# Half of the SSM output projection in three fp32r products each, with the heads' bias folded into the masks: one decode step of a hybrid decoder layer

**Profile.** The page is one execution under the profiler, slowest core; times in us unless marked ns, Lnnn a source line. Parts: engine busy times, 40 slices in busy tenths (PEclk is TensorE's granted clock), DMA queues, the critical chain, the costliest instruction groups (busy, mean ns, idle before and its releaser), DMA issues.

```text
span 1369.6 us, 24671 instructions
## 1 busy us (share of the span) xinstructions
PE 1311.7 (96%) x10197; PEld 650.5 (47%) x10197; DVE 567.6 (41%) x890; ACT 291.3 (21%) x597; POOL 169.0 (12%) x232
## 2 busy tenths in 40 slices
PE   9998999999999999999999999999999999999996
PEld 7997899977764333333333333333333322333322
DVE  5988999878336422132213221112222122222114
ACT  6768665643201100000000000000000000000002
POOL 1005873404000100000000000000000000000000
PEclk9999999999999999999999999999999999999998
DMA  9998998999998999999999999999999999999994
GB/s 269 343 385 252 367 371 281 383 354 382 415 365 346 389 424 428 424 429 425 430 427 427 428 427 428 424 429 424 428 427 428 428 428 426 426 429 426 430 425 191
DMA packets 113637, 539.93 MB, mean 394 GB/s; under 512 B 12901, under 2 KB 76501, under 8 KB 80773
## 3 DMA queue, kind: packets, MB, share of 16 engines
q1 hardware_dynamic: 103866, 524.91, 94.8%
q10 hardware_dynamic: 8448, 9.83, 2.2%
q0 software_dynamic: 1264, 4.35, 0.9%
HBM read 522.69 MB, written 60.56 MB: 426 GB/s over the span
## 4 chain that ended last, share of the span: by engine, by line
PE 64%; DMA 26%; DVE 4%; ACT 3%; issue 1%; POOL 1%; SPq 1%; ACTq 0%; POOLq 0%; DVEq 0%
PE psum L2327 21%; DMA wnat<-in_w_down_dram 10%; PE psum L2350 10%; DMA wmx<-in_w_down_dram 8%; DMA whm<-in_w_down_dram 6%; PE psum L2313 5%; PE psum L1846 4%; PE psum L1847 4%; PE psum L1848 4%; PE psum L2048 3%; PE psum L2373 3%; PE psum L2179 2%; PE psum L2377 2%; DMA wraw<-in_w_in_dram 1%; PE psum L2358 1%
## 5 line engine op out<-in xcount | busy, mean ns | idle before, releaser
L1721 DVE STREAM_TRANSPOSE hturn<-psum 128x1024 f32<-128x1024 f32 x32 | 40.0, 1250 | 403.1 <-PE psum L2327 403.1
L1846 PE MATMUL psum<-xh,wh 128*128 128x264 f32 x592 | 173.7, 293 | 4.6 <-ACT zz L807 3.9
L1847 PE MATMUL psum<-xl,wh 128*128 128x264 f32 x592 | 168.9, 285 | 0.0
L1848 PE MATMUL psum<-xh,wlow 128*128 128x264 f32 x592 | 168.9, 285 | 0.0
L1075 ACT ACTIVATE sg<-hb 128x512 f32<-128x512 f32 x32 | 20.2, 631 | 523.5 <-DVE hb L1730 523.5
L2327 PE MATMUL psum<-wmh,xst 128*32 128x512 f32 x1056 | 118.6, 593 | 1.1 <-DVE xst L1687 0.8
L1846 PEld LDWEIGHTS psum<-xh,wh 128*128 128x128 f32 x592 | 112.8, 190 | 11.4 <-ACT zz L807 5.6
L740 POOL COPY gcol<-gm 128x3 f32 (+1 forms) x32 | 17.3, 541 | 810.6 <-DVE hb L1725 809.9
L1847 PEld LDWEIGHTS psum<-xl,wh 128*128 128x128 f32 x592 | 112.9, 191 | 1.4 <-issue 1.4
L1848 PEld LDWEIGHTS psum<-xh,wlow 128*128 128x128 f32 x592 | 112.3, 190 | 0.0
L2350 PE MATMUL psum<-wnat,hst 128*64 128x512 f32 x400 | 91.6, 598 | 13.9 <-DMA wnat<-in_w_down_dram 10.5
(11 more groups left out here) (449 smaller groups left out, 1710.8 us busy)
## 6 DMA issues: line engine op xcount, KB each, us to landing
wmh<-in_w_gate_up_dram SPq DMA_DIRECT2D x33, 2048.0 KB, 34.4
spare<-in_w_gate_up_dram SPq DMA_DIRECT2D x21, 2048.0 KB, 30.4
wnat<-in_w_gate_up_dram SPq DMA_DIRECT2D x20, 2048.0 KB, 36.8
wnat<-in_w_down_dram SPq DMA_DIRECT2D x20, 2048.0 KB, 34.6
wraw<-in_w_in_dram SPq DMA_DIRECT2D x37, 1024.0 KB, 9.9
out_dram<-in_cache_kv_w_dram SPq DMA_DIRECT2D x32, 1023.5 KB, 11.7
whm<-in_w_gate_up_dram SPq DMA_DIRECT2D x12, 2048.0 KB, 35.6
wmx<-in_w_gate_up_dram SPq DMA_DIRECT2D x11, 2048.0 KB, 37.0
```

Source lines behind the costliest of these rows:

```text
L1721: v.transpose(hturn[:, :].rearrange("p (f c i) -> p f c i", c=4, i=QW), psum[:, at:at + 2, :].rearrange("p h (f i c) -> p (h f) c i", c=4, ...
L1846: mm(out, hi[:, k, :], xh[:, k, :], start=(k == 0), stop=False)
L1847: mm(out, hi[:, k, :], xl[:, k, :], start=False, stop=False)
L1848: last = mm(out, lo[:, k, :], xh[:, k, :], start=False, stop=(k == KT - 1))
```

**Starting point.**

| | us |
|---|---|
| runs of the kernel before | 1373.94 median, 1371.09 to 1374.25 (3 runs) |
| the profiled execution, its own time | 1371.33 |
| its span, first to last instruction | 1369.6 |
| TensorE matmuls, busy | 1311.7 (96%) |
| VectorE, busy | 567.6 (41%) |
| ScalarE, busy | 291.3 (21%) |
| GpSimd, busy | 169.0 (12%) |
| DMA | 539.93 MB, mean 394 GB/s |
| mean granted TensorE clock | 0.991 of 2.4 GHz |

**Task.**

```python
proj = u @ w_in                                   # z, xbc, dt, q, k, v, gate_a, gate_b
y = (ssd_scan(...) + d_skip * xs) * silu(z)       # T x 2048, the Mamba-2 branch
branch_a = group_rms_norm(y, ssm_norm_g) @ w_out_ssm       # 2048 -> 1024
s = q . k / 8 - slopes[h] * distance ; s = where(valid, s, -inf)   # 12 heads, 3 dilations
p = exp(s - logsumexp(s)) ; o = p @ v ; o = merge of the 3 groups by softmax(logsumexp)
branch_b = o @ w_out_attn
mix = (sigmoid(gate_a) * branch_a + sigmoid(gate_b) * branch_b) @ w_out
x1 = layer_norm(ALPHA * x + mix)
x2 = layer_norm(ALPHA * x1 + moe_ffn(x1))         # top 4 of 32 experts, 12.6 MB of weights each
```

**Modification.** Parts 2, 3, 6, 7, 10, 11, 14 and 15 (the second half of the contraction for each pair of output tiles) are made of three fp32r products. For that ScalarE writes high copies of the weights of each such part into one of three buffers (`ssm_split`) and of `zz` groups 2 and 3 (`norm_split`); VectorE makes the lows (`ssm_low`, `norm_low`). The positions in the streams are in the diff. The bias of a head is no longer made: the masks hold -distance and -1e30, scores are scaled by 1/(8 slope), and the slope comes back as the scale of the exponential. The sample values are loaded by SyncE. Some buffers move, four expert places change their order, three semaphores are folded into shared ones, and part 8 goes ahead of the loop.

```diff
+            wsh = sb(high_ring, "wsh", [P, 2, CH // 2], F32R)
+        wsh2 = place(XB + 4224, "wsh2", [P, CH // 2], F32R)
+        zhi = place(XX - 128, "zhi", [P, ZT, T], F32R)
+        zlo = place(ZA, "zlo", [P, ZT, T], F32R)
...
+        SSM_SPLIT = (2, 3, 6, 7, 10, 11, 14, 15)
+        def ssm_high(n):
+            return (wsh[:, 0, :], wsh[:, 1, :], wsh2[:, :])[SSM_SPLIT.index(n) % 3]
+        SPLIT_ACT = ("w2", "w3", "z2", "z3", "w6", "w7", "w10", "w11", "w14", "w15")
+        SPLIT_DVE = ("z2", "w2", "z3", "w3", "w6", "w7", "w10", "w11", "w14", "w15")
...
-            return (whm[:, 0:2, :], wmh[:, 0:2, :], wmh[:, 2:4, :], wmx[:, :, :], None, wnat[:, 0:2, :], wnat[:, 2:4, :],
+            return (wmh[:, 0:2, :], wmh[:, 2:4, :], whm[:, 0:2, :], wmx[:, :, :], None, wnat[:, 0:2, :], wnat[:, 2:4, :],
... SyncE, behind block i
+                elif i == N_SSM:
+                    sp.wait_ge(S("qk_done"), TS)
+                    for gi in range(3):
+                        n, vc = cached(gi, 1)
+                        sp.dma_start(vsel[gi][0:n], vc).then_inc(S("vsel_in"), 16)
... ScalarE
+            def ssm_split(n):
+                native_ready(act, n // 2)
+                at = SSM_SPLIT.index(n)
+                if at == 2:
+                    act.wait_ge(*reached("rstd_ready"))
+                elif at > 2:
+                    ssm_used(act, SSM_SPLIT[at - 3])
+                a.activation(ssm_high(n), ssm_part(wnat, n), ACT.Copy).then_inc(S("high_done"), 1)
+            def norm_split(gi):
+                act.wait_ge(S("zz_ready"), gi + 1)
+                a.activation(zhi[:, 4 * gi:4 * gi + 4, :], zz[:, 4 * gi:4 * gi + 4, :], ACT.Copy).then_inc(S("high_done"), 1)
             slot(71)
+            ssm_split(2)
             slot(72)
+            ssm_split(3)
             slot(73)
+            act.wait_ge(S("pssm_out"), 16 * GROUPS)
             load_keys(2)
+            for gi in (2, 3):
+                norm_split(gi)
...
             for h in range(NH):
+                if h == 1:
+                    ssm_split(6)
+                elif h == 6:
+                    ssm_split(7)
+                elif h == 10:
+                    ssm_split(10)
                 act.wait_ge(S("amax_ready"), h + 1)
...
-            load_values(0)
-            load_values(1)
             act.wait_ge(S("aexp_done"), NH)
             a.activation(ast[:, 3, :, :], ast[:, 2, :, :], ACT.Ln).then_inc(stage("aln_done"), 1)
+            ssm_split(11)
             act.wait_ge(*reached("adiff_ready"))
...
             scaled(1)
+            ssm_split(14)
             for n in range(NH):
...
+                if n == 7:
+                    ssm_split(15)
+                if n == 8:
+                    act.wait_ge(*reached("sarg_ready"))
+                    a.activation(ss[:, :, :], ss[:, :, :], ACT.Exp).then_inc(stage("sexp_done"), 1)
... VectorE
+            def ssm_low(n):
+                high_ready(dve, f"w{n}")
+                v.tensor_tensor(ssm_part(wlow, n), ssm_part(wnat, n), ssm_high(n).bitcast(F32),
+                                ALU.subtract).then_inc(S("low_done"), 1)
...
-                own.then(v.scalar_tensor_tensor(out=bs, in0=rel[:, :], scalar=-SLOPES[h], in1=masks[:, h // HG, :],
-                                                op0=ALU.mult, op1=ALU.add))
+                if h in (1, 3):
+                    norm_low(2 + h // 2)
+                elif h in (2, 4):
+                    ssm_low(1 + h // 2)
+                elif h == 8:
+                    ssm_low(6)
...
             for b in range(TS // 2):
                 query_times_keys(b)
+                if b == 1:
+                    ssm_low(7)
...
             for b in range(TS // 2, TS):
                 query_times_keys(b)
+            ssm_low(10)
             gated_a(1)
+            ssm_low(11)
... ssm_low(14) ahead of the wait for sexp_done, ssm_low(15) behind selfo_ready; then TensorE
+                if n in SSM_SPLIT:
+                    low_ready(pe, f"w{n}")
...
+                        mm(out, hi[:, k, cols], zhi[:, f, :], start=(f == 0), stop=False)
+                        mm(out, hi[:, k, cols], zlo[:, f, :], start=False, stop=False)
+                        last = mm(out, lo[:, k, cols], zhi[:, f, :], start=False, stop=(f == ZT - 1))
...
+            from_ssm(8)
             keys = [min(P, PAST // d) for _, d in DIL]
             for n in range(NH + 1):
...
-                if n in (2, 5, 8, 11):
+                if n in (3, 6, 9):
                     from_ssm(8 + n // 3)
```

More of the change, by code:

```diff
@@ L145, in build @@
             keys2 = sb(high_ring, "keys2", [P, TS, 256])
+        with ExitStack() as high_ring:
             vsel0 = sb(high_ring, "vsel0", [P, TS, 256])
+            wsh = sb(high_ring, "wsh", [P, 2, CH // 2], F32R)
         sb(keep, "wh_room", [P, 2 * CH])
@@ L215, in build @@
         masks = place(XB + 3072, "masks", [P, 3, 3 * P])
-        bias = place(XB + 4224, "bias", [P, 2, 3 * P])
+        relw = place(XB + 4224, "relw", [P, 2, 3 * P])
+        wsh2 = place(XB + 4224, "wsh2", [P, CH // 2], F32R)
         rel = place(XB + 4992, "rel", [P, 3 * P])
@@ L219, in build @@
         pT = place(XB + 5568, "pT", [P, 2, 3 * P])
-        reli = bias[:, 0, :].bitcast(I32)
-        relb = bias[:, 1, :].bitcast(I32)
+        reli = relw[:, 0, :].bitcast(I32)
+        relb = relw[:, 1, :].bitcast(I32)
         pa = place(HA + 4096, "pa", [P, NH, 3 * P])
@@ L235, in build @@
         sback = place(SA + 7344, "sback", [TS, P])
-        vsel1 = place(XX, "vsel1", [P, TS, 256])
-        ss = place(XX + 2048, "ss", [TS, NH, P + 1])
+        vsel1 = place(HA + 2048, "vsel1", [P, TS, 256])
+        ss = place(QK + 2832, "ss", [TS, NH, P + 1])
+        zhi = place(XX - 128, "zhi", [P, ZT, T], F32R)
+        zlo = place(ZA, "zlo", [P, ZT, T], F32R)
         selfo = place(SM, "selfo", [TS, NH * DH])
@@ L271, in build @@
         gm = sb(moe, "gm", [P, 3, NE])
+        cnt = sb(moe, "cnt", [P, 4, NE])
+        sb(moe, "router_gap", [P, 5])
+        wr = sb(moe, "wr", [P, KT, NE])
+        br = sb(moe, "br", [P, NE])
+        lncol = sb(moe, "lncol", [P, KT])
         fifth_b = sb(moe, "fifth_b", [P, CH])
@@ L1205, in convolve @@
                     if m < CW - 1:
-                        steps.then(last)
+                        own.then(last)
                 t = ctmp[:, u % 3, :, TP:T]
@@ L1402, in _, with merge_weights @@
                 own.then(v.tensor_reduce(ast[:, 0, 1, h:h + 1], pa[:, h, P:3 * P], X, ALU.max))
[L1403 removed]
+                v.tensor_scalar(ast[:, 1, :, h:h + 1], ast[:, 0, :, h:h + 1], -SLOPES[h], None, ALU.mult).then_inc(
                     S("amax_ready"), 1)
[L1406 removed]
+            def merge_weights(st, peak, add, ready):
                 def by_group(k):
@@ L1411, in merge_weights @@
                 dve.wait_ge(*reached(ready[0]))
-                own.then(v.tensor_tensor(st(3), st(3), st(0), ALU.add))
+                own.then(v.tensor_tensor(st(3), st(3), st(peak), add))
                 lse = by_group(3)
@@ L2042, in from_ssm @@
                     pe.wait_ge(S("a_read"), pair)
-                if r % 2 == 0:
-                    native_ready(pe, c)
-                w = wnat[:, native_slot(c), :].rearrange("p (k n) -> p k n", k=KT)
-                for odd in range(2):
-                    for k in range(4 * (r % 2), 4 * (r % 2) + 4):
-                        last = mm(bank[6 + odd][:, 0:T], w[:, k, odd * P:(odd + 1) * P], zz[:, KT * (r // 2) + k, :],
-                                  start=(r == 0 and k == 0), stop=(r == 3 and k == KT - 1))
-                if r % 2:
-                    last.then_inc(S("native_used"), 1)
+                if n in SSM_SPLIT:
+                    low_ready(pe, f"w{n}")
+                    hi, lo = (w.rearrange("p (k n) -> p k n", k=4) for w in (ssm_high(n), ssm_part(wlow, n)))
+                else:
+                    native_ready(pe, n // 2)
+                    w = ssm_part(wnat, n).rearrange("p (k n) -> p k n", k=4)
+                for odd in range(2):
+                    out, cols = bank[6 + odd][:, 0:T], slice(odd * P, (odd + 1) * P)
+                    for k in range(4):
+                        f = 4 * r + k
+                        if n not in SSM_SPLIT:
+                            last = mm(out, w[:, k, cols], zz[:, f, :], start=(f == 0), stop=False)
+                            continue
+                        mm(out, hi[:, k, cols], zhi[:, f, :], start=(f == 0), stop=False)
+                        mm(out, hi[:, k, cols], zlo[:, f, :], start=False, stop=False)
+                        last = mm(out, lo[:, k, cols], zhi[:, f, :], start=False, stop=(f == ZT - 1))
+                last.then_inc(S("native_used" if r % 2 else "half_used"), 1)
             def weights_turn(n):
```

90 lines of the change are left out of this document (43 added, 47 removed).

**Estimate beforehand.** The prediction took the expert weight stream, started once part 15 ends, to bound the kernel. Its terms summed to L - 314.4 = +10.5 us at L = 324.9, so 1384.5 on the median's footing, range 1376.5 to 1391.5.

**Effect.** Change in run time: +0.83%.

The changed kernel takes **1384.74 us** (median of 4 runs, 1382.79 to 1385.77), the kernel before in the same comparison 1373.91: ratio **1.0083, 95% interval 1.0068 to 1.0097**. It is slower by 0.8%, where 0.3% can be told from no change, and 0.2 us from the predicted 1384.5. The profiled execution took 1385.77 (span 1384.1), 14.4 more than the profiled one of before. The medians differ by 10.8, because the profile of before lies 2.6 under its median and that of after 1.0 above.

The account below looks back on a forecast made before the run.

Parts of the forecast that it names:

- The end follows part 15: The end of product part 15 releases the last w_out load, then the expert stream; the kernel's end moves equally.
- The wait at head 10: ScalarE, splitting part 10 ahead of head 10's exponentials at about 310 us, stands until w_out_ssm block 5 lands, estimated 324.9.
- The landing L: Moment when w_out_ssm block 5 lands and releases ScalarE: estimated 324.9 us, between 319.5 and 331.0.
- The even half: Removed ScalarE queue traffic costed by even sharing between queues: 6.0 of block 5's 12.1 us, sum +8.8.
- From L to the turns: Chain behind block 5's landing: coefficients at L + 8.2, turns of the weights begin at L + 21.7.
- The parts given back: Parts 10, 11, 14 and 15 on TensorE, behind the stall, each 0.70 us shorter: 2.8 us less.
- The samples' wait: TensorE's wait ahead of the samples' turns, 0.31 us before, grows by about 1.5.
- the sum L - 314.4: Added time of the kernel: (L + 21.7) - 334.8 - 2.8 + 1.5, which gives +10.5 us at L = 324.9.
- The clock: TensorE's low clock after standing: part 7 slow but hidden, part 8 possibly 1.7 us more; taken as nothing, range widened.
- The prediction's other sum: The sum if part 8 on TensorE ran at the low clock, 1.7 us more: +12.2.
- The second wait: Rival: ScalarE's split of part 14 waits for block 7 ahead of the turns; +18.0, 1392 us; chance 0.12.
- The gain of the shorter parts: Rival, faster: block 5 lands before ScalarE needs it, eight parts save 5.6 us if VectorE's lows hide, 1368.3; chance 0.05.

Follow-up runs that it names:

- run 8: run 7 with the three cache copies behind block 4 in SyncE's queue moved behind blocks 9 to 11: 1376.20 us, ratio 1.0015.
- run 6: The changed kernel with no part split and part 8 back in the turn loop: 1373.74 us, ratio 0.9995.
- run 7: The changed kernel with the splits of parts 10, 11, 14 and 15 in the turn loop and part 8 back there: 1373.92 us, ratio 1.0000.
- run 1: The kernel before with one added wait: ScalarE waits for w_out_ssm block 5 ahead of head 10's exponentials; 1383.36 us, ratio 1.0075.
- run 3: The changed kernel with splits 10 and 11 behind the merge exponential and split 14 at step 4 of the turn loop: 1376.25 us, ratio 1.0031.
- run 5: The changed kernel with no part split, part 8 still ahead of the turns: 1376.68 us, ratio 1.0021.
- run 10: run 2 with GpSimd's 4 MB of zeros held until w_out_ssm block 7 has landed: 1379.08 us, ratio 1.0045.
- run 2: The changed kernel with split 10 moved behind the merge exponential, next to split 11: 1392.49 us, ratio 1.0110.
- run 9: run 7 with SyncE's three loads of the sample values moved right behind block 7: 1370.39 us, ratio 0.9984.
- run 4: The changed kernel with the three cache copies behind block 4 in SyncE's queue moved behind blocks 9 to 11: 1383.06 us, ratio 1.0060.

**Why the prediction was right.**

**The end follows part 15.** Right for this change: +13.3 at block 12 and 14.4 in the profiled times. Run 8 shows the limit of it: "plus a fixed amount of traffic" is the condition, and it was broken there. The change itself moves the sample values from ScalarE's queue to SyncE's, which the prediction costed at nothing, with 0.4 to 0.6 us for an issue and the values landed before 360. The three issues took 17.38 us together, and with landings at least 21.3 us after them no value was there before 365. In the change the cost is nothing even so, since TensorE is late anyway, but in runs 6 and 7 it waits 0.44 and 2.06 us for the values.

**The wait at head 10.** Right, in place and size, and shown by run 1: the wait without the change costs 1.0075. Runs 3, 5 and 7 show the other direction: without the waits most or all of the loss is gone.

**The landing L.** Estimated 324.9, measured 326.14. Its two parts were off in opposite directions, so the closeness is partly luck. The block was issued 2.6 us earlier (316.32 against 318.89), where I had taken 1.8 us for the traffic gone from 310 to 320, and it landed 2.3 us faster (9.8 against 12.1), where I had taken 4.3: together 4.9, not 6.1. The even half, which would have put L at 323.2, is further away still. One landing is a poor measure, however: in the eleven profiles without the sample values in ScalarE's queue at that time, block 5 took 8.1 us (run 1) to 10.8 us (run 10), so the traffic was worth anything from 1.3 to 4.0 us.

**From L to the turns.** Coefficients at L + 8.1 (I had 8.2), turns at L + 21.8 (21.7). This hand-made schedule from rows of before was the part of the sum that came out closest.

**The parts given back.** 3.04 us each (part 10: 361.40 to 364.44; part 11: 368.21 to 371.24) against 3.67, so 0.63 and not 0.70; four of them 2.5, not 2.8. The samples' wait grew from 0.31 to 1.54, by 1.2, not 1.5. These two errors cancel. With the measured L, the sum L - 314.4 gives +11.7.

**The clock.** This is the term that was mis-sized: I took nothing, and named part 8 as the place for 1.7 us. Part 8 ran in 3.83, but part 13 in 5.51, +1.7. 11.7 + 1.7 = 13.4 against the 13.3 measured at block 12. The prediction's other sum, by the Trainium skill's "TensorE: Matmul & The Clock Gate", section on HAM oscillation, was +12.2 at L = 324.9. Its 1.7 us were for part 8, behind the long waits, and there the trace doesn't bear it out; the same 1.7 us came at part 13, behind a wait of 1.54 us.

**What hid an error.** The +10.5 was laid on the median, and the medians differ by 10.8, but the two profiled runs by 14.4. Some 1.4 us of that is there before the change acts: the first scores stand at 284.92 instead of 283.56, in the range of 283.07 to 285.66 in which they stand in the twelve profiles. Counted from there block 12 is 11.9 us later, near the medians' 10.8. Another 1.1 us (14.4 against 13.3) comes behind block 12. So the 0.2 us between 1384.5 and 1384.74 are luck: the sum missed 1.7 us for the clock and put L 1.2 us too early, and the medians happen to differ by less than the profiles. I didn't trace that scatter's cause, and so a term of 1 us in sums of single profiles, the close 13.4 against 13.3 above among them, isn't proven by them.

**The rivals.** The second wait was not there in the change: block 7 landed at 342.4, 16.3 us behind block 5 (estimated 15.7, needed 20). It is real, however, as soon as the first one is taken out (run 2), for the reason that I gave against it: the zeros come behind the coefficients. The gain of the shorter parts is there in the trace (part 13 at 366.45 in run 7 against 367.58); in time only run 9 shows it, 0.2% of this kernel with an interval that ends at 0.9997.

**What to carry to other kernels.**

An in-order engine that prepares data for a later stage must not stand in front of an earlier stage's chain: put the copy behind the work that others wait for, at the last place where its result is still in time, and look up when its input lands before you place it. When a wait is taken out, list what is queued next on that engine with an input still under way, since that wait was hidden by the first. And where a kernel ends in a full weight stream, an earlier issue only counts if the load also lands earlier: look at the landing, and at what stands around it in the queue.

**What the runs showed of the hardware.**

**Behind the same short wait a part ran at full rate in three kernels and slower in three.** Six kernels have part 8 ahead of the turns and the same wait of 1.54 or 1.55 us ahead of the samples' turns. In the change, run 4 and run 5 the product behind it, part 13, ran 5.51, 5.39 and 5.39 us; in runs 2, 3 and 10 it ran 3.83. In run 5 the stretch was (TensorE busy 8.00 of 8.00, clock 0.79):

```profile
368.00:376.00 8.00, 8.00 (x60) 5.62 (x64) 2.28 (x5) 0.38 (x3) 0.00 (x0) 0.79 1.14 443
```

and in run 3:

```profile
373.00:380.00 7.00, 7.00 (x68) 4.64 (x68) 3.42 (x6) 0.39 (x3) 0.00 (x0) 1.00 0.91 325
```

The work ahead of it is much the same, with parts 10 and 11 in fp32r in five of the six (not in run 5); what decides stays open. With the wait at 0.31 us (before, runs 1 and 6 to 9) part 13 ran 3.83 each time. That the wait is the cause isn't shown by this, but it is the first thing to remove.

**Three issues can hold a queue for 20 us.** SyncE's three issues of the sample values, 2.5 MB, took 17.38 us in the change, 19.41 in run 7, 22.09 in run 9 and 25.16 in run 8, the longest single one 13.6 us in the change and 14.7 in run 9, while ScalarE's issues of the same loads took 0.38 to 0.65 each in run 1. Whatever stands behind them on SyncE waits as long; in run 9 no later product waited for it, since the next load, w_out_attn, issued at 356.06, isn't needed before 383.95.

**Zeros in another queue held up a load by some 10 us.** Run 10 tests it by itself, and the landings of block 7 in all twelve profiles agree with it: 22.2 to 25.9 us with GpSimd's 4 MB under way, 13.5 to 14.9 without.
